# A hybrid decoder layer on eight cores: its input loaded and projected in three groups of tokens

## The diff under test

x is loaded as three groups of tokens, tiles 0 to 2, 3 to 5 and 6 to 8 (274, 384 and 384 columns), each in two halves of four k-tiles, and each into a place of its own. The kv weight units are loaded between the halves of the first group, and the constants after all of x and three more units. TensorE begins with the kv products of the first group, unit by unit over its three tiles, and goes on tile by tile. ScalarE squares k-tiles 4 to 7 of a group in one pass, in place; GpSimd squares 0 to 3 and adds the eight up, so that each group takes one ones-product, three in all, where before each of the eight k-tiles took three. The root is worked out and turned group by group, and the kv tiles are taken from PSUM by group, through five banks instead of four. The ones, the mean's factor and eps come from memsets. The xbc products use the three groups as their column pieces, and wait for the roots as the diff shows.

Of the diff only new lines are shown; the lines that they replace are in the functions above.

```diff
+GROUP_TILES = ((0, 3), (3, 6), (6, 9))
...
+    NG, HK = len(GROUP_TILES), KD // 2
+    groups = [group_cols(i) for i in range(NG)]
+    span = [cols.stop - cols.start for cols in groups]
+    raw_at = -(-g.raw_at // 32) * 32
+    raw_home = (g.wup_at, raw_at, raw_at + 4 * KD * span[1])
+    x_raw = [nc.alloc_sbuf_tensor_at(f"p_x_raw{i}", [P, KD, span[i]], F32, offset=raw_home[i]) for i in range(NG)]
+    assert 4 * KD * span[0] <= 4 * 2 * KV * WUP and raw_at + 4 * KD * (span[1] + span[2]) <= g.raw_at + 4 * CT * RAWW
 
...
+    SUM_BANK, AT_RCOL = (5, 7, 2), 400
+
+    def sum_of(i):
+        return ps[:, SUM_BANK[i], 0:span[i]]
...
+    KV_BANKS = (0, 1, 3, 4, 6)
+
     def kv_bank(t):
-        return (0, 1, 3, 4)[t % 4]
+        return KV_BANKS[t % len(KV_BANKS)]
...
+            def tokens(i, h):
+                at = KD * groups[i].start + h * HK * span[i]
+                sp.dma_start(x_raw[i][:, h * HK:(h + 1) * HK, :].rearrange("p k r -> p (k r)"), a["xT"][:, at:at + HK * span[i]]).then_inc(S[f"x{i}{h}"], 16)
+
+            for h in range(2):
+                tokens(0, h)
+                weights(2 * h)
+                weights(2 * h + 1)
+            for i in range(1, NG):
+                for h in range(2):
+                    tokens(i, h)
+            for n in range(4, 7):
+                weights(n)
+            sp.dma_start(g.con[:, :], a["consts"]).then_inc(S["consts"], 16)
...
+            chain = Chain(S["pool_chain"])
+
+            def added(i, at, other, n):
+                x = x_raw[i]
+                return pool.tensor_tensor(out=x[:, at:at + n, :], in0=x[:, at:at + n, :], in1=x[:, other:other + n, :], op=ALU.add)
+
+            for i in range(NG):
+                x = x_raw[i]
+                pool.wait_ge(S["x_lo_done"], KD * i + HK)
+                chain(pool, pool.tensor_tensor(out=x[:, 0:HK, :], in0=x[:, 0:HK, :], in1=x[:, 0:HK, :], op=ALU.mult))
+                chain(pool, added(i, 0, 2, 2))
+                chain(pool, added(i, 0, 1, 1))
+                pool.wait_ge(S["sq_high"], i + 1)
+                chain(pool, added(i, 4, 6, 2))
+                chain(pool, added(i, 4, 5, 1))
+                added(i, 0, 4, 1).then_inc(S["sq_added"], 1)
+            pool.wait_ge(S["x_lo_done"], KD * NG)
+            pool.wait_ge(S["sq_used"], NG)
...
+            def token_high(i, h):
+                act.wait_ge(S[f"x{i}{h}"], 16)
+                for k in range(h * HK, (h + 1) * HK):
+                    act.activation(x_hi[:, k, groups[i]], x_raw[i][:, k, :], ACT.Copy, scale=attn_g[:, k:k + 1]).then_inc(S["x_hi_done"], 1)
+
+            def squares(i):
+
+                act.wait_ge(S["x_lo_done"], KD * (i + 1))
+                act.activation(x_raw[i][:, HK:KD, :], x_raw[i][:, HK:KD, :], ACT.Square).then_inc(S["sq_high"], 1)
+
+            def token_rstd(i):
+                act.wait_ge(S["sq_used"], i + 1)
+                if i == 0:
+                    act.wait_ge(S["cleared"], 1)
+                act.activation(rbc[:, groups[i]], sum_of(i), ACT.Ln, bias=eps[:, :]).then_inc(S["ss_ln"], 1)
+                act.wait_ge(S["ss_ln"], i + 1)
+                act.activation(rbc[:, groups[i]], rbc[:, groups[i]], ACT.Exp, scale=-0.5).then_inc(S["rbc_exp"], 1)
+
+            def latents_of_group(i):
+
...
+                act.wait_ge(S["rcol_ready"], i + 1)
+                if i == 0:
...
+                lo = max(first, 1)
+                act.activation(rstd[:, lo:end], ps[:, 2, AT_RCOL + lo:AT_RCOL + end], ACT.Copy).then_inc(S["rstd_done"], 1)
+                act.wait_ge(S["rstd_done"], i + 1)
+                for t in range(first, end):
...
+                    act.wait_ge(S["kv_ready"], t + 1)
+                    act.activation(g.ckv[0:R, t, :], ps[0:R, kv_bank(t), 0:NKV], ACT.Copy, scale=rstd[0:R, t:t + 1]).then_inc(S["kv_taken"], 1)
+                    act.wait_ge(S["kv_taken"], t + 1)
...
+            for h in range(2):
+                token_high(0, h)
+                high(2 * h)
+                high(2 * h + 1)
+            squares(0)
+            token_high(1, 0)
+            token_high(1, 1)
+            squares(1)
+            token_rstd(0)
+            token_high(2, 0)
+            latents_of_group(0)
+            token_high(2, 1)
+            token_rstd(1)
+            squares(2)
             high(4)
             high(5)
...
+            latents_of_group(1)
+            token_rstd(2)
+            latents_of_group(2)
...
+            def token_low(i, h):
+                dve.wait_ge(S[f"x{i}{h}"], 16)
...
+                    dve.wait_ge(S["x_hi_done"], KD * i + k + 1)
+                    dve.scalar_tensor_tensor(out=x_lo[:, k, groups[i]], in0=x_raw[i][:, k, :], scalar=attn_g[:, k:k + 1],
+                                             in1=x_hi[:, k, groups[i]].bitcast(F32), op0=ALU.mult, op1=ALU.subtract).then_inc(S["x_lo_done"], 1)
...
+            def token_rstd(i):
+                dve.wait_ge(S["rbc_exp"], i + 1)
+                refined(chain, dve, rbc[:, groups[i]], sum_of(i), EPS, acc[:, groups[i]]).then_inc(S["rbc_done"], 1)
...
+            for h in range(2):
+                token_low(0, h)
+                low(2 * h)
+                low(2 * h + 1)
+            token_low(1, 0)
+            token_low(1, 1)
+            token_rstd(0)
+            token_low(2, 0)
+            token_low(2, 1)
+            token_rstd(1)
             low(4)
             low(5)
+            token_rstd(2)
+            dve.wait_ge(S["rbc_done"], NG)
+            dve.wait_ge(S["halo_cleared"], 1)
...
+            def sum_squares(i):
+                pe.wait_ge(S["sq_added"], i + 1)
+                pe.matmul(sum_of(i), mean[:, :], x_raw[i][:, 0, :], start=True, stop=True).then_inc(S["sq_used"], 1)
...
+                pe.wait_ge(S["rbc_done"], i + 1)
+                for t in range(*GROUP_TILES[i]):
+                    ins = pe.matmul(ps[0:rows(t), 2, AT_RCOL + t:AT_RCOL + t + 1], rbc[0:1, cols_of(t)], one[:, :], start=True, stop=True)
+                ins.then_inc(S["rcol_ready"], 1)
...
+            pe.wait_ge(S["cleared"], 1)
+            for m in range(4):
+                pe.wait_ge(S["lo_done"], at_unit["kv", m] + 1)
+                pe.wait_ge(S["x_lo_done"], HK * (m // 2 + 1))
+                for t in range(*GROUP_TILES[0]):
+                    ins = latents(t, m)
+                    if m == 3:
+                        ins.then_inc(S["kv_ready"], 1)
+            sum_squares(0)
+            for t in range(GROUP_TILES[1][0], NT):
+                i = [first for first, _ in GROUP_TILES].index(t) if t in [first for first, _ in GROUP_TILES] else None
+                if t >= len(KV_BANKS):
+                    pe.wait_ge(S["kv_taken"], t - len(KV_BANKS) + 1)
...
+                    if i is not None and m % 2 == 0:
+                        pe.wait_ge(S["x_lo_done"], KD * i + HK * (m // 2 + 1))
+                    ins = latents(t, m)
...
+                if t == 3:
+                    turn_rstd(0)
+                if t == 5:
+                    sum_squares(1)
+                if t == 6:
+                    turn_rstd(1)
...
+                parts = groups if j < CT - 1 else [slice(0, T0), slice(TOKS - OWN - 4, TOKS)]
                 for i, cols in enumerate(parts):
+                    if j == 0:
+                        if i == 1:
+                            pe.wait_ge(S["kv_taken"], len(KV_BANKS))
+                        else:
+                            pe.wait_ge(S["rbc_done"], 1 + i // 2)
...
+                    if j == 0 and i == 0:
+                        sum_squares(2)
+                    if j == 0 and i == 1:
+                        turn_rstd(2)
...
-            "xT": np.ascontiguousarray(seq.T.reshape(KD, P, TOKS).transpose(1, 0, 2)),
+            "xT": np.concatenate([seq[group_cols(i)].T.reshape(KD, P, -1).transpose(1, 0, 2).reshape(P, -1) for i in range(len(GROUP_TILES))], axis=1),
```

More of the change, by code:

```diff
@@ L126, in keys_of, with group_cols @@
     return slice(0, META) if t == 0 else slice(META + (t - 1) * P, META + t * P)
+def group_cols(i):
+    first, end = GROUP_TILES[i]
+    return slice(cols_of(first).start, cols_of(end - 1).stop)
 def rows(t):
@@ L201, in project_block @@
     RAW = len(raw_w)
-    XR = 4
-    x_raw, sq = [g.raw[:, i, 1:RAWW] for i in range(XR)], [g.raw[:, XR + i, 1:RAWW] for i in range(2)]
+    mean, one, eps = sb("mean", [P, P]), sb("one", [1, 1]), sb("eps", [P, 1])
+    NG, HK = len(GROUP_TILES), KD // 2
[5 more added lines that the diff above has]
+    assert 4 * KD * span[0] <= 4 * 2 * KV * WUP and raw_at + 4 * KD * (span[1] + span[2]) <= g.raw_at + 4 * CT * RAWW
     acc, th = [nc.alloc_sbuf_tensor_at(f"p_{n}", [P, TOKS], F32, offset=g.wup_at + 4 * KV * WUP * i) for i, n in enumerate(("acc", "th"))]
     junk = th[:, 0:QL]
-    third = -(-TOKS // 3)
-    pieces = [(5 + i, slice(i * third, min((i + 1) * third, TOKS))) for i in range(3)]
+    SUM_BANK, AT_RCOL = (5, 7, 2), 400
+    def sum_of(i):
+        return ps[:, SUM_BANK[i], 0:span[i]]
```

(76 more changed lines are left out.)

## The computation

```python
def rmsnorm(x, g):
    r = lax.rsqrt(jnp.mean(xf * xf, axis=-1, keepdims=True) + EPS)
    return (xf * r * g.astype(jnp.float32)).astype(x.dtype)
def project(x, g, w):                        # x (t, 1024), w (1024, 1960)
    return jnp.split(rmsnorm(x, g) @ w, IN_SPLITS, axis=-1)
z, xbc, dt_raw, c_q, c_kv, kr_raw = project(hp, attn_norm_g[l], w_in[l])
```

## Baseline

| what | before |
|---|---|
| median of 3 runs, us | 520.62 (517.87 to 521.33) |
| the profiled execution's own time, us | 520.16 |
| its span on the slowest core (core 1), us | 518.4 |
| spans of the eight cores, us | 507.9 to 518.4 |
| mean granted clock of TensorE on core 1 | 0.950 |
| TensorE busy | 479.5 us (92%) |
| VectorE busy | 231.8 us (45%) |
| ScalarE busy | 164.1 us (32%) |
| GpSimd busy | 17.5 us (3%) |

### Profiler output for the unedited kernel

One profiled execution on the slowest core, in us unless ns is written; L12 is line 12 of the kernel. 1 busy time (PEld: TensorE's weight loads), 2 busy tenths in 40 slices (PEclk: granted clock), 3 DMA queues, 4 the chain that ended last, 5 costly groups with the idle time before them and its releaser, 6 DMA issues. The chain is left out here.

```text
span 518.4 us, 7806 instructions; the slowest of 8 cores (507.9 to 518.4 us)
## 1 busy us (share of the span) xinstructions
PE 479.5 (92%) x3206; PEld 412.3 (80%) x3206; DVE 231.8 (45%) x476; ACT 164.1 (32%) x342; POOL 17.5 (3%) x39
## 2 busy tenths in 40 slices
PE   2799999999979999699999989599899999999997
PEld 1479999999745687588888746367699999999996
DVE  1870026778653827357565653544446311111111
ACT  3753323224734645453444412224312100000000
POOL 0000030000015010000000000000000000000000
PEclk9988999998988999889999978879999999999999
DMA  7862011115239930000000000099989478994001
GB/s 220 257 189 81 2 32 31 32 32 162 82 110 104 256 47 0 11 0 1 1 12 1 0 1 0 12 323 327 344 291 301 162 244 299 302 310 147 1 1 41
DMA packets 14444, 61.78 MB, mean 119 GB/s; under 512 B 5621, under 2 KB 6791, under 8 KB 10759
## 3 DMA queue, kind: packets, MB, share of 16 engines
q1 hardware_dynamic: 13688, 56.56, 34.2%
q0 software_dynamic: 720, 4.72, 4.9%
HBM read 60.30 MB, written 0.98 MB: 118 GB/s over the span
## 5 line engine op out<-in xcount | busy, mean ns | idle before, releaser
L1752 PE MATMUL ps<-f_nT,f_wgu 128*128 128x129 f32 x704 | 80.9, 274 | 0.4 <-DVE f_nT L1627 0.3
L1752 PEld LDWEIGHTS ps<-f_nT,f_wgu 128*128 128x128 f32 x704 | 79.6, 191 | 0.8 <-DVE f_nT L1627 0.8
L476 PE MATMUL ps<-p_x_hi,p_w_lo 128*128 128x348 f32 (+3 forms) x136 | 43.8, 322 | 0.0
L476 PE MATMUL ps<-p_x_hi,p_w_hi 128*128 128x348 f32 (+3 forms) x136 | 43.7, 321 | 0.0
L476 PE MATMUL ps<-p_x_lo,p_w_hi 128*128 128x348 f32 (+3 forms) x136 | 43.7, 321 | 0.0
L1763 PE MATMUL ps<-f_pr,f_wdn 128*128 128x129 f32 x352 | 40.9, 274 | 0.0
L1763 PEld LDWEIGHTS ps<-f_pr,f_wdn 128*128 128x128 f32 x352 | 40.1, 191 | 0.0
L1172 PE MATMUL ps<-e_wup_hi,k_latT_hi 128*128 128x512 f32 (+1 forms) x80 | 36.1, 451 | 0.0
L1554 ACT ACTIVATE f_pr<-f_pr 128x258 f32<-128x258 f32 x11 | 4.6, 417 | 97.9 <-DVE f_pr L1637 97.9
L476 PE MATMUL ps<-p_w_hi,p_x_hi 128*128 128x296 f32 (+5 forms) x104 | 34.9, 335 | 0.0
L476 PE MATMUL ps<-p_w_lo,p_x_hi 128*128 128x296 f32 (+5 forms) x104 | 34.5, 331 | 0.0
(11 more groups left out here) (382 smaller groups left out, 858.0 us busy)
## 6 DMA issues: line engine op xcount, KB each, us to landing
f_wgu<-w_gu SPq DMA_DIRECT2D x11, 2048.0 KB, 13.8
f_wdn<-w_dn SPq DMA_DIRECT2D x11, 1024.0 KB, 7.6
e_raw<-xT SPq DMA_DIRECT2D x8, 521.0 KB, 7.3
f_wout<-w_out SPq DMA_DIRECT2D x1, 4096.0 KB, 19.4
e_heads_a<-w_units SPq DMA_DIRECT2D x6, 512.0 KB, 5.4
p_raw_w<-w_units SPq DMA_DIRECT2D x3, 512.0 KB, 4.0
p_raw_q<-w_units SPq DMA_DIRECT2D x3, 512.0 KB, 5.0
e_heads_a<-w_uq SPq DMA_DIRECT2D x1, 1152.0 KB, 6.1
```

What stands on the lines that cost most here:

```text
L476: ins = pe.matmul(dst, *((ws, xs) if turned else (xs, ws)), start=first and m == 0, stop=last and m == 2)
L1752: ins = pe.matmul(ps[:, ff_bank(i, half), b * TK:(b + 1) * TK], wgu[i % RING][:, k, cols], nT[:, k, :], start=(k == 0), stop=(k == KD - 1))
```

## On the chip

New time over old: 0.9866, so faster.

The changed kernel takes 513.02 us (median of 10 runs), the kernel before 520.16 us beside it; the ratio is 0.9866, with an interval of 0.9838 to 0.9894. That is 7 us faster, where 15 were forecast: 513 us lies just above the range of 499 to 512. The ratio, and the times given for the experiments, leave out the runs in which some cores ran at a lower clock than the rest.

What follows compares the result with a forecast made beforehand. TensorE, without idle time from the kv products up to 136 us, was taken to set the pace, so their earlier start moves all that follows: 20.3 - 5.1 = 15.2 us gained, 505 us predicted, range 499 to 512.

Steps and rivals of the forecast that it cites:

- The earlier start: Start of the kernel: kv products begin on TensorE from about 10 us on, 20 us earlier; 20.3 us in the sum.
- The sum: First 62 us of the kernel: 20.3 us from earlier kv products less 5.1 us given back, 15.2 us gained.
- The step that failed: GpSimd's 11,500 elements at 2.3 ns each need 26 us, have until about 47 us, so are hidden.
- The wait for the second group's low parts: In the kv products: the last half of the second group is split only at about 22 us, costing 0.5 us.
- TensorE's wait for the first group's root: At the first turn: TensorE ready near 24 us, VectorE's refinement ends near 26.5 us; costs 2.6 us.
- The first group's products: First kv products on TensorE: at 0.142 us a product, the first group ends near 20 us.
- The ones-products: On TensorE: three of two passes, at no more than 0.43 us a pass, add about 2 us.
- what the sum gave back in all: 5.1 us taken off the 20.3 us: 0.5 for splitting, 2.6 for the first root, about 2 for ones-products.
- its way to fail: GpSimd or ScalarE, mid-chain, serves each group late: three waits of 7 us leave nothing, 521 us; no separate chance given.

## Looking back

### Why the gain was half of what was forecast

505 us was forecast, with a range of 499 to 512; it took 513.0, and 520.2 before the change. The main cause: GpSimd's squares and sums stop VectorE. Eight low-part passes of 384 columns took 10.75 us beside them and 4.34 us with GpSimd's part left out, and with that part left out the kernel took 502.4 us instead of 513.0. With the same sums made by VectorE itself it took 503.0 and 503.7 us, so what costs is who does them, and not the work.

- The earlier start was right. The forecast had the kv products begin 20 us earlier, near 10 us; they began at 11.14 us on the slowest core, 19.3 us earlier than on the slowest core before (30.47), and at 9.8 to 11.6 us on the eight cores. The sum carried 20.3 us for this, where its own terms (8 us for the loads and 2.5 for the splits, against 30.5) give 20.0; nothing hangs on the difference.
- The step that failed: GpSimd's squares and sums were put at 26 us that cost nothing, as it "has until about 47 us, so it is hidden". Its own sums were indeed not what TensorE waited for (the last add of the second group ended at 35.0 us and was used at 43.4). But it was priced as an engine of its own, and its price fell on VectorE: a pass of 384 columns took 1.20 us instead of 0.61. That cost the kernel about 10 us (513.0 against 502.4), where the sum had 0.
- The wait for the second group's low parts was put at 0.5 us, on passes at VectorE's own speed. It was 4.6 us; with GpSimd's part left out it was gone, as was every other wait in this stage.
- TensorE's wait for the first group's root (the first turn) was put at 2.6 us and was 1.6 us, but the turn came at 34.2 us and not at 26.5. Without GpSimd's part it came at 26.50 us, which agrees by luck: the root was ready at 25.7 us, and TensorE, forecast to stand ready at 24, got there only at 26.5 and had no wait. With the sums on VectorE it waited 1.9 us and turned at 27.3.
- The first group's products were forecast to end near 20 us, at 0.142 us a product. They ended at 22.45 us: TensorE began 1.1 us later than forecast, and the first 14 products lay 0.25 us apart and not 0.14, which cost some 1.5 us. 0.25 us is also the step at the granted clock of 0.50 from 29.7 to 38.2 us, though the profile gives 1.00 for the first stretch.
- The ones-products, 2 us in the sum, were about right: 0.62 us for the first group and 0.81 for the second. But what the sum gave back in all, 5.1 us, was too much for a kernel in which GpSimd doesn't run beside VectorE: the stretch from the first kv product to the first xbc product grew from 33.4 us to 33.8 with GpSimd's part left out, and to 36.3 with the sums on VectorE (core 4).
- The clock was not in the sum. TensorE fell to the lower of its levels (granted clock 0.50, 1.2 instead of 2.4 GHz) at about 28 us, after it had stood idle since 24.7 us, and was back at 1.00 at about 38.4 us; that was some 10 us of the stage. With TensorE kept busy by products that nobody reads, the granted clock of the same core from 30 to 40 us was 1.00 instead of 0.57, and the first xbc product came 1.2 us earlier. It is the smaller part, since most of the slow stretch lay ahead of a turn that VectorE set.
- The account on the slowest cores: 19.3 us from the earlier start; 7.7 lost ahead of the first turn and 1.9 behind it against the kernel without GpSimd's part, and 0.7 for what is different even then (without that part the stretch up to the first xbc product is 33.8 us against 33.4, and begins 0.3 us later). That is 9.1 us at the first xbc product. Behind it the changed kernel's slowest core takes 1.5 us more than the slowest before (456.0 against 454.5), which puts it at 7.6 us, the difference of the spans.
- No cause can be given for these last 1.5 us: from the first xbc product to the end the eight cores of the kernel before took 445.9 to 455.3 us, those of the changed kernel 452.2 to 456.0, and core 4 with TensorE kept busy, with the last group's ones-product and turn in the same place, 449.7. So the gain of a single core isn't the gain of the slowest: core 4 itself had a span of 509.3 us before and 510.8 after.
- The prediction named as its way to fail that GpSimd or ScalarE, now in the middle of the chain, serves each group late. The place was right and the mechanism wrong: what was late was VectorE's low parts and roots beside GpSimd, and not a sum of GpSimd's own.

The trace of the kernel before held the warning. Its timeline, core 1, where GpSimd turns the rotary keys by seven short passes:

```profile
65.72 0.50 POOL L284 TENSOR_TENSOR e_kr<-g_ys 128x144 f32<-128x144 f32 x1
...
67.07 1.25 DVE L387 TENSOR_TENSOR p_w_lo<-e_heads_a,p_w_hi 128x1024 fp32r<-128x1024 f32 x1 [27.18 <-ACT p_w_hi L302]
67.33 1.35 POOL L284 TENSOR_TENSOR e_kr<-g_ys 128x144 f32<-128x144 f32 x1
```

The same GpSimd pass takes 0.50 us alone and 1.35 us when a VectorE pass is under way. The Trainium skill, "SBUF — State Buffer", section "Who interferes with whom", says that a VectorE instruction with two SBUF inputs contends with a GpSimd instruction that reads SBUF, and one with at most one such input, outside its two-port modes, doesn't. By that rule the low-part passes, which read x and its high part, had to stop; the trace agrees, with 1.20 us beside GpSimd and 0.61 without it.

### What to carry to other kernels

Before work that reads SBUF is put on GpSimd, look at what VectorE does in the same stretch. Here it cost VectorE nothing where VectorE was idle or read one of its tiles from PSUM (0.44 us with and without GpSimd); where both tiles lay in SBUF, passes grew to twice their length (1.20 us against 0.61), so count the GpSimd pass as time of VectorE as well. And VectorE did the same work faster itself (1.75 us against 2.90 for 1536 elements). When one engine's passes grow in a changed kernel while another engine's of the same shape do not, look at what runs beside them before looking at the loads. And when TensorE waits, keep apart the wait and the lower clock after it: removing most of the lower clock gave some 2 us, removing the cause 10.

### What the runs showed of the hardware that was not expected

- The rows fit a VectorE that is stopped until a GpSimd pass ends, and not one slowed in proportion. Of its three low-part passes that began from 22.3 to 25.8 us in the changed kernel, core 4, the first had begun just before a GpSimd pass of 3.06 us (22.43 to 25.49 us) and took its usual 0.60 us; the second began at 22.8 us, beside it, took 3.10 us and so ended about 0.4 us after it. The numbers are shortest, median and longest in ns:

```profile
L461 DVE SCALAR_TENSOR_TENSOR p_x_lo<-p_x_raw,p_attn_g,p_x_hi x3: 603/2150/3098, 22.3 to 25.8; 128x384 fp32r<-128x384 f32 x3
```

- GpSimd is held up in turn. These are 20 equal passes of 512 elements, put into the kernel before where nobody reads them, core 4; the shortest takes 1.04 us, the median 1.92:

```profile
L275 POOL TENSOR_TENSOR e_z<-e_z x20: 1039/1918/2090, 1.7 to 32.7; 128x512 f32<-128x512 f32 x20
```

- ScalarE is not touched by GpSimd's passes: with and without them its pass of 1042 columns took 1.15 us and that of 384 columns 0.60.
